# A chunked recurrence on dense 64 by 64 tiles in place of block-diagonal 128 by 128 ones

### What is the reference?

```python
def rwkv7_scan(r, w, k, v, a, b):
    """S_t = S_{t-1} diag(w_t) + (S_{t-1} a_t) b_t^T + v_t k_t^T ;  y_t = S_t r_t."""
    def step(S, inp):
        r_t, w_t, k_t, v_t, a_t, b_t = inp
        sa = jnp.einsum('bhij,bhj->bhi', S, a_t)
        S = (S * w_t[:, :, None, :] + sa[..., None] * b_t[:, :, None, :]
             + v_t[..., None] * k_t[:, :, None, :])
        y = jnp.einsum('bhij,bhj->bhi', S, r_t)
        return S, y
    ...
    _, ys = lax.scan(step, S0, xs)
```

### What does the change do?

All factors become dense: each of the 128 partitions holds 64 columns for each pair, and `product` does two matmuls for each pair, one on partitions 0 to 63 and one on 64 to 127, each with 64 rows and 64 columns of weights, writing to the same 64 partitions of the bank. The block-diagonal copies and the GpSimd and VectorE instructions that made them are gone. The masks are 64 wide. The moves out of PSUM are 256 columns wide instead of 512. The four transposes of a chunk (`BT`, `KT`, `VT`, `Wt`) become products with an identity of 64 by 64. The product `KA` stands one group earlier in the order, and the first product of the step no longer waits for `X`. Only the core is shown; the other calls change in the same way.

```diff
-    def product(self, bank, lhs, rhs, first=True, last=True, cols=P):
+    def product(self, bank, lhs, rhs, first=True, last=True):
 
         for c in range(4):
-            out = bank[:, c * cols:(c + 1) * cols]
-            if len(rhs.shape) == 4:
-                out = out.rearrange("p (a l) -> p a l", l=LC)
-            ins = self.mm(out, lhs[:, c * P:(c + 1) * P], rhs[:, c], first and c == 0, last)
+            for rows in (slice(0, HD), slice(HD, P)):
+                factor = rhs[rows, c]
+                if len(rhs.shape) == 4:
+                    out = by_input(bank)[rows, c]
+                else:
+                    out = bank[rows, c * LC:(c + 1) * LC]
+                ins = self.mm(out, lhs[rows, c, :], factor, first and c == 0, last)
         return ins
...
         yield
-        pe.wait_ge(*s["chunk_dve"]("bdB", ci))
-        self.product(B[4], b["bdB"], ar).then_inc(*done("BA"))
-        pe.wait_ge(*s["pool_step"]("bdA", ci))
-        self.product(B[6], bdA, bk[:, :, 0, :], cols=LC).then_inc(*done("AB"))
+        if ci:
+            pe.wait_ge(*s["chunk_dve"](("W", 2), ci - 1))
+        self.product(B[4], bk[:, :, 0, :], ar).then_inc(*done("BA"))
+        self.product(B[6], ar[:, :, 0, :], bk[:, :, 0, :]).then_inc(*done("AB"))
+        if ci:
+            pe.wait_ge(*s["moved"]("VT", ci - 1))
+        self.product(B[5], bk[:, :, 1, :], ar).then_inc(*done("KA"))
         yield
         pe.wait_ge(*s["chunk_dve"]("near_t", ci))
-        self.product(B[7], b["near_t"], by_pair(b["near"])).then_inc(*done("2"))
-        self.product(B[6], b["near"], by_pair(b["near_t"])).then_inc(*done("2t"))
-        pe.wait_ge(*s["pool_step"]("bdK", ci))
-        self.product(B[5], b["bdK"], ar).then_inc(*done("KA"))
+        self.product(B[7], b["near_t"], b["near"]).then_inc(*done("2"))
+        self.product(B[6], b["near"], b["near_t"]).then_inc(*done("2t"))
...
-        self.transposes(B[5], b["bdB"]).then_inc(*done("BT"))
+        self.product(B[5], bk[:, :, 0, :], ident).then_inc(*done("BT"))
...
-            dve.tensor_copy(dst, src[:]).then_inc(*step.mark(name, ci))
+            dve.tensor_copy(dst, by_head(src[:, 0:4 * LC])).then_inc(*step.mark(name, ci))
...
+        self.product(B[0], b["AK"][par], b["VT"][par], last=False)
         if ci:
             pe.wait_ge(*s["chunk_dve"]("X", ci - 1))
-        self.product(B[0], half("AK"), by_pair(half("VT")), last=False)
-        self.product(B[0], half("bdA"), by_pair(X), first=False).then_inc(*done("Z"))
+        self.product(B[0], ar[:, :, 0, :], X, first=False).then_inc(*done("Z"))
...
-        for c in range(4):
-            q, y = slice(c * P, (c + 1) * P), B[3][:, c * LC:(c + 1) * LC]
-            self.mm(B[2][:, q], self.c("ident"), X[:, q], c == 0, False)
-            self.mm(B[2][:, q], half("KT")[:, q], half("VT")[:, q], False, False)
-            self.mm(y, X[:, q], self.chunk_inputs(ci)[0][:, c, 1, :], c == 0, False)
-            self.mm(y, half("VT")[:, q], b["RK"][:, par, c, :], False, False)
+        self.product(B[2], self.chunk_mask(5), X, last=False)
+        self.product(B[2], b["KT"][par], b["VT"][par], first=False, last=False)
+        self.product(B[3], X, ar[:, :, 1, :], last=False)
+        self.product(B[3], b["VT"][par], b["RK"][par], first=False, last=False)
```

More of the change, by code:

```diff
@@ L151, in constants @@
     c["causal_t"] = np.where(i[:, None] <= i[None], 0.0, NEG)
-    s, t = i[:, None] % LC, i[None] % LC
-    same = (i[:, None] // LC == i[None] // LC)
+    s, t = i[:, None] % LC, np.arange(LC)[None]
     near = s // 16 == t // 16
[L156 to L161, removed]
+    c["rwkv"] = np.concatenate([near & (s < t), near & (s > t), ~near & (s < t), s < t, s <= t, s == t], 1) * 1.0
     c["reset"] = np.broadcast_to((np.arange(T) % LC != 0) * 1.0, (P, T))
@@ L212, in pipeline, with by_head, by_input @@
     together(attend(n - 1, (n - 1) % 2), following)
[L215 to L228, removed]
+def by_head(ap):
+    return ap.rearrange("p (c l) -> p c l", c=4)
+def by_input(bank):
+    return bank.rearrange("p (c a l) -> p c a l", c=4, a=2)
 class Signal:
@@ L263 @@
     "normed", "dve_lo", "x_done", "multiplied", "masked", "dve_step", "copied", "weighed", "added", "chunk_dve", "scaled", "gathered",
-    "slot_lo", "pool_lo", "pool_step", "pool_gathered",
+    "slot_lo", "pool_lo", "pool_gathered",
 )
@@ L428, in plan_memory @@
                 rw.update(new(st1, ("lora_parts",), lora_parts=[3, T]))
-            rw.update(new(st, AR=[2, 4, T], v=[4, T], gate=[4, T], masks=[4 * P + LC], reset=[T], rstd=[T], rt=[8],
+            rw.update(new(st, AR=[2, 4, T], v=[4, T], gate=[4, T], masks=[6 * LC], reset=[T], rstd=[T], rt=[8],
                                less=[19], plast=[4, NCH], st=[16], lam=[8]))
@@ L444, in plan_memory @@
                 with ExitStack() as st2:
-                    b = new(st2, X=[T], bdA=[2, T], AK=[2, T], RB=[2, 4, LC], RK=[2, 4, LC], BT=[2, T], KT=[2, T], VT=[2, T], W=[2, T],
-                            pw_t=[T], Ww=[T], near=[T], near_t=[T], far=[T], pw=[T], bdB=[T], bdK=[T], bdV=[T])
-                    self.ch = {name: buf[:] for name, buf in b.items()}
+                    tile = 4 * LC
+                    b = new(st2, X=[tile], AK=[2, tile], RB=[2, tile], RK=[2, tile], BT=[2, tile], KT=[2, tile], VT=[2, tile], W=[2, tile],
+                            pw_t=[tile], Ww=[tile], near=[tile], near_t=[tile], far=[tile], pw=[tile])
+                    self.ch = {name: by_head(buf[:]) if len(buf.shape) == 2 else tuple(by_head(buf[:, n, :]) for n in (0, 1)) for name, buf in b.items()}
                 with ExitStack() as st2:
@@ L450, in plan_memory @@
             for n, name in enumerate(("Wy", "Z", "U")):
-                self.ch[name] = self.mix[:, n, :]
+                self.ch[name] = by_head(self.mix[:, n, 0:4 * LC])
             tiles = lambda buf: buf.rearrange("p a c t -> p (a c) t")
@@ L1347, in pe_chunks @@
         pe, s = self.pe, self.s
+        pe.wait_ge(*s["rwkv_in"]())
         pe.wait_ge(*s["dve_step"]("state"))
@@ L1367, in chunk_inputs, with chunk_mask @@
         return tuple(self.rw[name][:, :, :, now].rearrange("p a c l -> p c a l") for name in ("AR", "BK"))
-    def pool_chunks(self):
-        for ci in range(NCH):
-            self.pool_prepare(ci, ci % 2)
+    def chunk_mask(self, n):
+        return self.rw["masks"][:, n * LC:(n + 1) * LC].unsqueeze(1).broadcast_to([P, 4, LC])
     def pe_prepare(self, ci, par):
         pe, s, b, B = self.pe, self.s, self.ch, self.bank
-        bdA, W, (ar, bk) = b["bdA"][:, par, :], b["W"][:, par, :], self.chunk_inputs(ci)
+        (ar, bk), ident, v = self.chunk_inputs(ci), self.chunk_mask(5), self.rw["v"][:, :, ci * LC:(ci + 1) * LC]
         done = lambda name: s["product"].mark("c", name, ci)
         yield
-        pe.wait_ge(*s["chunk_dve"]("bdB", ci))
-        self.product(B[4], b["bdB"], ar).then_inc(*done("BA"))
-        pe.wait_ge(*s["pool_step"]("bdA", ci))
-        self.product(B[6], bdA, bk[:, :, 0, :], cols=LC).then_inc(*done("AB"))
+        if ci:
[5 more added lines that the diff above has]
+        self.product(B[5], bk[:, :, 1, :], ar).then_inc(*done("KA"))
         yield
         pe.wait_ge(*s["chunk_dve"]("near_t", ci))
-        self.product(B[7], b["near_t"], by_pair(b["near"])).then_inc(*done("2"))
-        self.product(B[6], b["near"], by_pair(b["near_t"])).then_inc(*done("2t"))
-        pe.wait_ge(*s["pool_step"]("bdK", ci))
-        self.product(B[5], b["bdK"], ar).then_inc(*done("KA"))
+        self.product(B[7], b["near_t"], b["near"]).then_inc(*done("2"))
+        self.product(B[6], b["near"], b["near_t"]).then_inc(*done("2t"))
         yield
@@ L1390, in pe_prepare @@
         pe.wait_ge(*s["chunk_dve"]("2", ci))
-        self.product(B[7], b["pw_t"], by_pair(b["pw"])).then_inc(*done("4"))
-        self.product(B[6], b["pw"], by_pair(b["pw_t"])).then_inc(*done("4t"))
+        self.product(B[7], b["pw_t"], b["pw"]).then_inc(*done("4"))
+        self.product(B[6], b["pw"], b["pw_t"]).then_inc(*done("4t"))
         pe.wait_ge(*s["chunk_dve"]("RB", ci))
-        self.product(B[4], b["pw_t"], by_pair(b["Ww"])).then_inc(*done("grow2"))
+        self.product(B[4], b["pw_t"], b["Ww"]).then_inc(*done("grow2"))
         yield
@@ L1397, in pe_prepare @@
         pe.wait_ge(*s["chunk_dve"]("4", ci))
-        self.product(B[6], b["near"], by_pair(b["near_t"])).then_inc(*done("8t"))
+        self.product(B[6], b["near"], b["near_t"]).then_inc(*done("8t"))
         pe.wait_ge(*s["chunk_dve"]("grow2", ci))
-        self.product(B[4], b["near_t"], by_pair(b["Ww"])).then_inc(*done("grow4"))
+        self.product(B[4], b["near_t"], b["Ww"]).then_inc(*done("grow4"))
         pe.wait_ge(*s["chunk_dve"]("RK", ci))
-        self.transposes(B[5], b["bdB"]).then_inc(*done("BT"))
+        self.product(B[5], bk[:, :, 0, :], ident).then_inc(*done("BT"))
         yield
@@ L1405, in pe_prepare @@
         pe.wait_ge(*s["chunk_dve"]("grow4", ci))
```

(82 more changed lines are left out.)

### What did one profiled run look like?

One profiled execution on the slowest core, in us unless ns is written; L12 is line 12 of the kernel. 1 busy time (PEld: TensorE's weight loads), 2 busy tenths in 40 slices (PEclk: granted clock), 3 DMA queues, 4 the chain that ended last, 5 costly groups with the idle time before them and its releaser, 6 DMA issues.

```text
span 3148.6 us, 33897 instructions
## 1 busy us (share of the span) xinstructions
PE 2920.0 (93%) x13880; PEld 2339.8 (74%) x13880; DVE 1308.4 (42%) x2066; ACT 1075.6 (34%) x1615; POOL 1244.6 (40%) x1036
## 2 busy tenths in 40 slices
PE   7999977988888999989998999999998988899998
PEld 5888755677876888878885888787865655688886
DVE  3231054453445322055513443234514876556631
ACT  4232244611124222233323332223425424444431
POOL 5444432431015544545543333333343312355553
PEclk9999999989999999999998999999999999999999
DMA  3222211110001222322221113131231101122222
GB/s 135 106 94 83 98 54 47 65 52 1 1 14 67 94 97 88 98 92 94 94 97 44 61 63 106 62 107 62 86 112 54 64 21 40 68 94 94 97 89 82
DMA packets 39755, 234.43 MB, mean 74 GB/s; under 512 B 4264, under 2 KB 4392, under 8 KB 19120
## 3 DMA queue, kind: packets, MB, share of 16 engines
q1 hardware_dynamic: 37104, 224.66, 20.5%
q10 hardware_dynamic: 2496, 7.59, 0.8%
HBM read 227.96 MB, written 4.28 MB: 74 GB/s over the span
## 4 chain that ended last, share of the span: by engine, by line
PE 83%; DVE 9%; ACT 4%; POOL 2%; issue 1%; DMA 0%; SPq 0%; ACTq 0%; POOLq 0%; DVEq 0%
PE bank L356 81%; PE bank L374 2%; POOL slot_lo L342 1%; DVE h_lo L578 1%; DVE x L592 1%; ACT slot_hi L330 1%; POOL acc L1927 0%; DVE y L590 0%; DVE st L1065 0%; DVE S L2964 0%; ACT vT L873 0%; DMA slot<-in_wstream 0%; DVE S L2967 0%; DVE st L2969 0%; DVE mix L1501 0%
## 5 line engine op out<-in xcount | busy, mean ns | idle before, releaser
L342 POOL TENSOR_TENSOR slot_lo<-slot,slot_hi 128x512 fp32r<-128x512 f32 (+2 forms) x964 | 1150.8, 1225 | 1652.7 <-ACT slot_hi L330 1652.7
L356 PE MATMUL bank<-h_hi,slot_hi 128*128 128x512 f32 (+1 forms) x1544 | 629.4, 408 | 71.3 <-DVE h_lo L578 39.2
L356 PE MATMUL bank<-h_lo,slot_hi 128*128 128x512 f32 (+1 forms) x1544 | 611.2, 396 | 0.0
L356 PE MATMUL bank<-h_hi,slot_lo 128*128 128x512 f32 (+1 forms) x1544 | 611.0, 396 | 0.0
L330 ACT CAST slot_hi<-slot 128x1024 fp32r<-128x1024 f32 (+2 forms) x482 | 426.4, 934 | 525.1 <-PE bank L356 518.3
L356 PEld LDWEIGHTS bank<-h_hi,slot_hi 128*128 128x128 f32 (+1 forms) x1544 | 294.3, 191 | 161.3 <-issue 54.9
L356 PE MATMUL bank<-xs_hi,slot_hi 128*128 128x512 f32 x896 | 368.2, 411 | 12.5 <-DVE xs_lo L578 12.4
L356 PE MATMUL bank<-xs_hi,slot_lo 128*128 128x512 f32 x896 | 352.9, 394 | 0.0
L356 PE MATMUL bank<-xs_lo,slot_hi 128*128 128x512 f32 x896 | 351.7, 392 | 0.0
L356 PEld LDWEIGHTS bank<-h_hi,slot_lo 128*128 128x128 f32 (+1 forms) x1544 | 294.0, 190 | 65.7 <-issue 0.9
L356 PEld LDWEIGHTS bank<-h_lo,slot_hi 128*128 128x128 f32 (+1 forms) x1544 | 294.7, 191 | 61.8 <-issue 3.8
(11 more groups left out here) (437 smaller groups left out, 3668.4 us busy)
## 6 DMA issues: line engine op xcount, KB each, us to landing
slot<-in_wstream SPq DMA_DIRECT2D x159, 1024.0 KB, 4.8
slot<-in_wstream SPq DMA_DIRECT2D x48, 704.0 KB, 3.9
slot<-in_wstream SPq DMA_DIRECT2D x33, 512.0 KB, 3.3
group_natural<-O ACTq DMA_DIRECT2D x1, 2112.0 KB, 13.5
O<-group_natural ACTq DMA_DIRECT2D x4, 528.0 KB, 10.4
x<-in_x SPq DMA_DIRECT2D x2, 1024.0 KB, 10.5
skew<-bias_by_distance ACTq DMA_DIRECT2D x1, 2048.0 KB, 11.0
out_x<-x SPq DMA_DIRECT2D x2, 1024.0 KB, 4.4
```

The source lines that it names most:

```text
L342: ins = pool.tensor_tensor(self.slot_lo[n % 2][:, piece], self.slot[n % 2][:, piece], self.slot_hi[n % 2][:, piece].bitcast(F32), ALU.subt ...
L356: return self.pe.matmul(out, w, rhs, start=start, stop=stop, skip_group_check=True)
```

### How fast was the old version?

| | before |
|---|---|
| median of 3 runs | 3153.95 us (3151.48 to 3154.79) |
| the profiled execution's own time | 3149.96 us |
| its span in the profile | 3148.6 us |
| TensorE matmul, busy | 2920.0 us (93%) |
| TensorE weight load, busy | 2339.8 us (74%) |
| VectorE, busy | 1308.4 us (42%) |
| ScalarE, busy | 1075.6 us (34%) |
| GpSimd, busy | 1244.6 us (40%) |

### What was predicted before the run?

TensorE was taken to set the pace, busy 25.1 of a chunk's 29.5 us. Some 9 us from products plus 1.8 from moves, less 1 to 2, gives 9 to 10 a chunk, 70 to 80 over eight: 3076 us, range 3048 to 3150.

### Did it help?

Faster: a run takes 2.9% less time than it did.

| | before | after |
|---|---|---|
| median of 4 runs | 3152.92 us (3151.48 to 3154.79) | 3060.64 us (3058.60 to 3062.60) |
| span of the profiled execution | 3148.6 us | 3061.3 us |
| TensorE matmul, busy | 2920.0 us | 2851.6 us |
| TensorE weight load, busy | 2339.8 us | 2268.9 us |
| VectorE, busy | 1308.4 us | 1269.8 us |

The ratio is 0.9707 (95% interval 0.9695 to 0.9718): the kernel is 92 us faster.

What follows compares the result with a forecast made beforehand.

Steps and rivals of the forecast that it cites:

- matmuls on alternating halves of the partitions run side by side: In TensorE products: four 128-column loads on alternating halves took 0.30 us in all, against about 0.5 one after another.
- the estimate for a product: On TensorE: sixteen loads of 64 columns, each taking half as long and running in pairs, cost about 0.45 us a product.
- about 9 us from TensorE in a chunk: In a recurrence chunk: 28 products at about 0.45 us take about 14 us, so TensorE loses some 9 us.
- 1.8 us for narrower moves: In a chunk's chain: seven moves out of PSUM at 0.41 us instead of 0.69 save 1.8 us.
- 1 to 2 us back: In a chunk: moves that longer products hid come to light and the tail keeps its latency, costing 1 to 2 us.
- the 78 of the forecast: Whole kernel: the forecast gain, stated as 70 to 80 us over the chunks, ending at 3076 us.
- The eight chunks that the prediction counted: In the recurrence: 9 to 10 us saved in each of eight chunks, 70 to 80 us in all.
- the vanished copies were off the path: In the recurrence: the block-diagonal copies that vanish were off the path, so no saving was counted for them.
- The feared case: TensorE products stay at 0.9 us or more and the four transposes double, near 3165 us; chance of slower 0.14.

### Why was the prediction right?

The main cause of the 92 us is that the two 64 by 64 quarters of a pair, one on partitions 0 to 63 and one on 64 to 127, work side by side. A product of all four pairs that took eight weight loads of 128 columns and 0.89 us takes sixteen loads of 64 columns and 0.47 us. With the same instructions in another order, the four matmuls of one half ahead of the four of the other, the quarters overlap only where the half changes, and the kernel lost 46 of the 92 us (3107.1 us). With half as many changes, every second product beginning with the other half, it ended at 3256.6 us, slower than before the change. Part of both losses is a lower granted clock (0.85 in the chunks of the first, 0.50 in the second), which came with these orders and with nothing else changed. Narrower tiles by themselves would be no gain in a product: within one quarter the matmuls start 0.058 us apart at the full clock, so sixteen in turn would take 0.93 us, an estimate, and not less than 0.89. They paid because the next instruction met the other quarter. The second cause is the narrower moves: made 512 columns wide again, they took back 29 us (3089.7 us), by estimate some 9 of them through a lower clock (0.88 over the chunks, against 0.96).

- The prediction read from an earlier stage that matmuls on alternating halves of the partitions run side by side (four loads of 0.11 us each in 0.30 us in all), and took over that it would hold for quarters with 64 columns. It holds: the estimate for a product was 0.45 us, and it measured 0.47. The Trainium skill, TensorEngine Tiling (Array Packing), section Key Properties, says that different tiles can execute weight loads and matmuls in parallel; the trace agrees with those 0.47 us.
- It took about 9 us from TensorE in a chunk. In the chain of waits, the work that ended last followed back from instruction to instruction, TensorE's part of a chunk went from 24.27 to 15.51 us, 8.8 less. The four transposes that became products neither gained nor cost much: 0.44 us each before and about 0.47 after.
- It took 1.8 us for narrower moves and gave 1 to 2 us back for moves that long products had hidden and for the tail. This term was mis-sized. The moves and the issue in the chain fell by 2.7 us, and in an undisturbed chunk nothing came back: two of the moves that stood in the chain before (`near_t`, and the one after the transpose of `Ww`) now end while TensorE still has another product to do. The first of them does so because the product `KA` was put one group earlier; with that order put back it stands in the chain again and a chunk takes 0.5 us more. This term is the main reason why the gain was 92 us and not the 78 of the forecast: an undisturbed chunk fell from 29.5 to 18.06 us, 11.4 less in place of 9 to 10. The eight chunks that the prediction counted are seven in the loop, which gained 77.5 us, and the first preparation and the last step, which gained 7.7 and 5.7.
- What did come back was not foreseen: in two chunks of the changed kernel the granted clock fell to 0.50 for some microseconds, and they took 20.81 and 19.55 us instead of 18.06, together 4.2 us.
- That the vanished copies were off the path was argued and not run by itself. It fits that in the chain of the kernel before they stand only once, with 1.2 us at the start of the recurrence. The new order of two products was tried: with the old order put back the kernel took 3061.8 us, within the scatter of the changed kernel's 3060.6.
- The feared case was that the two quarters take turns, or that issuing twice the instructions costs as much as the wide loads, so that a product stays at 0.9 us and the kernel ends near 3165 us. In the alternating order of the change neither holds: sixteen instructions took 0.47 us. The two other orders showed a part of it: a product took 0.57 us in the first and, at a clock of 0.50, 1.34 in the second, which at the full clock would be 0.75 by estimate. That the kernel ended at 3256.6 us, beyond the feared 3165, is by that estimate the clock, which the prediction did not count.

### What carries over to other kernels?

Where a block-diagonal 128 by 128 factor holds two 64 by 64 blocks, give each block its own matmul on its own quarter, and let successive matmuls alternate between the quarters; the order of issue alone decided here between 92 us faster (alternating), 46 us faster (half by half) and 102 us slower (half by half, with the fewest changes). Halve the moves out of PSUM in the same step, since short products bring them into the chain (29 us here, part of it through the clock). After such a change read the granted clock of the stage, not only the busy share.

### What did the runs show of the hardware?

- A busy TensorE need not have the full clock. With blocks of eight matmuls on one quarter, TensorE was busy for 37.9 of 40 us and the granted clock was 0.50 in every chunk of the loop; with the quarters alternating matmul by matmul it was 1.00 in chunks with 15.8 busy us of 18.06, and before the change 1.00 at 25.1 of 29.5.
- Matmuls on different quarters pass each other. With the four matmuls of one half issued ahead of the four of the other, the first matmul of a later product is recorded at 720.53 us and one of the product ahead of it at 720.59; within a quarter the records keep the order. The Trainium skill, TensorE: Matmul & The Clock Gate, Part 3, section The mechanism, says that matmuls start and end strictly in program order; the records of these starts differ, and the measurement decides.
- Overlap reaches only a little past a change of quarter: sixteen loads took 0.57 us with two changes to a product, as ten turns of 0.057 us would, so about three loads ran beside others at each change. With one change to a product they took 1.34 us at a clock of 0.50, about 13 turns of 0.105.
- Two quarters wrote the same PSUM bank, each its own 64 partitions, and still ran side by side: sixteen loads with their matmuls in 0.47 us.
